# A hybrid decoder layer on one core: seven products in the memory stage, norm rows spread by TensorE, other places for loads, gates and turns

**Profiler page.** One profiled execution on the slowest core, in us unless ns is written; L12 is line 12 of the kernel. 1 busy time (PEld: TensorE's weight loads), 2 busy tenths in 40 slices (PEclk: granted clock), 3 DMA queues, 4 the chain that ended last, 5 costly groups with the idle time before them and its releaser, 6 DMA issues. The chain is left out here.

```text
span 3064.3 us, 37080 instructions
## 1 busy us (share of the span) xinstructions
PE 2556.3 (83%) x16040; PEld 2153.9 (70%) x16040; DVE 1358.3 (44%) x1735; ACT 412.9 (13%) x882; POOL 824.3 (27%) x536
## 2 busy tenths in 40 slices
PE   8999999999999999888987989589666766676555
PEld 7899899999889899888987978488552222222221
DVE  0122001001100074785545455554698857556666
ACT  1122000021000011111100220010100012111111
POOL 0000000000000021233322234222256665665652
PEclk9999999999999999999998999799888877887777
DMA  8876378876847789999999999999999999999997
GB/s 330 275 293 243 138 288 292 305 284 252 329 143 273 260 345 424 425 416 409 403 423 403 396 421 387 422 421 424 399 389 422 422 422 422 422 422 421 422 422 308
DMA packets 126929, 1096.37 MB, mean 358 GB/s; under 512 B 13440, under 2 KB 22064, under 8 KB 28080
## 3 DMA queue, kind: packets, MB, share of 16 engines
q1 hardware_dynamic: 50512, 542.08, 44.9%
q0 software_dynamic: 76256, 551.94, 43.9%
HBM read 1084.52 MB, written 9.44 MB: 357 GB/s over the span
## 5 line engine op out<-in xcount | busy, mean ns | idle before, releaser
L602 PE MATMUL PS<-arena 128*128 128x128 f32 (+1 forms) x13696 | 1851.9, 297 | 93.7 <-DMA arena<-units 77.6
L602 PEld LDWEIGHTS PS<-arena 128*128 128x128 f32 x13696 | 1762.5, 193 | 177.5 <-DMA arena<-units 76.5
L975 PE MATMUL PS<-arena 128*128 128x512 f32 x880 | 500.3, 728 | 292.3 <-DMA arena<-peer_v,arena 277.1
L1400 DVE CUSTOM_DVE_ANT_0 arena<-arena 128x2048 f32<-128x2048 f32 x256 | 586.8, 2292 | 311.9 <-DMA arena<-peer_u,arena 304.2
L975 PEld LDWEIGHTS PS<-arena 128*128 128x128 f32 x880 | 199.5, 236 | 592.5 <-issue 543.1
L567 POOL DMA_INDIRECT arena<-peer_u,arena x256 | 407.6, 1592 | 718.9 <-DVE arena L1400 481.2
L567 POOL DMA_INDIRECT arena<-peer_v,arena x256 | 405.6, 1585 | 542.9 <-DVE arena L1410 321.3
L1410 DVE SCALAR_TENSOR_TENSOR arena<-arena 128x2048 f32<-128x2048 f32 x146 | 343.3, 2351 | 151.0 <-DMA arena<-peer_v,arena 147.4
L992 ACT ACTIVATE arena<-PS 128x512 f32<-128x512 f32 (+2 forms) x154 | 84.5, 549 | 1354.6 <-PE PS L602 1221.0
L1365 ACT ACTIVATE arena<-arena 128x128 f32<-128x128 f32 x110 | 44.2, 402 | 592.2 <-PE PS L975 591.9
L633 PE MATMUL PS<-arena 128*128 128x128 f32 x166 | 32.5, 338 | 90.7 <-DVE arena L1581 34.4
(11 more groups left out here) (190 smaller groups left out, 1080.2 us busy)
## 6 DMA issues: line engine op xcount, KB each, us to landing
arena<-units SPq DMA_DIRECT2D x243, 2048.0 KB
arena<-w_ukv SPq DMA_DIRECT2D x16, 512.0 KB, 12.1
arena<-ln_rows SPq DMA_DIRECT2D x6, 1024.0 KB, 13.9
arena<-ln_rows POOLq DMA_DIRECT2D x4, 1024.0 KB, 19.2
arena<-peer_u,arena POOLq DMA_INDIRECT x256, 23.8
arena<-peer_v,arena POOLq DMA_INDIRECT x256, 24.0
rb_scratch<-arena POOLq DMA_DIRECT2D x1, 3072.0 KB, 37.3
arena<-rb_scratch SPq DMA_DIRECT2D x12, 256.0 KB, 11.8
```

Source lines behind the costliest of these rows:

```text
L602: ins = mm(bank[:, first:first + rhs.shape[1]], lhs, rhs, start=k == 0, stop=k == KT - 1)
L975: ins = mm(Y[c], diag[:, n % 4 * P:(n % 4 + 1) * P], rows[b][:, c * 512:(c + 1) * 512], start=n == first_used[tb], stop=False, skip_group_ ...
L1400: mark(v.tensor_tensor_reduce(rows[b], rows[b], h_tok[tb], 1.0, 0.0, ALU.mult, ALU.add, dots[tb][:, e:e + 1]), dot_done, s + 1)
```

**Starting point.**

- median of 3 runs: 3066.95 us (3064.73 to 3069.41)
- the profiled execution: 3066.08 us, of which the span is 3064.3 us
- busy share of the span: PE 83%, PEld 70%, DVE 44%, POOL 27%, ACT 13%
- moved by DMA: 1096.37 MB, of these 243 units of 2 MB and 512 gathers of 1 MB
- mean granted TensorE clock: 0.921

**Reference program.**

```python
proj = h @ w_in                      # queries, keys, values and gates of both mixers
ya = hgrn2_branch(...) @ w_branch_a  # gated linear recurrence, chunks of 64
yb = dsa_branch(...) @ w_branch_b    # top-64 sparse attention, low-rank keys and values, bias by distance
mix = (sigmoid(gate_a) * ya + sigmoid(gate_b) * yb) @ w_mix_out
h = layer_norm(ALPHA * h + mix, ln1_g, ln1_b)
k, v = mem @ w_ck, mem @ w_cv        # mem: 256 x 2048, both weights 2048 x 2048
h = layer_norm(ALPHA * h + (softmax(h @ w_cq @ k.T * scale) @ v) @ w_co, ln2_g, ln2_b)
# PEER: 8 heads x 16 of 16384 experts for each token, a row of u and a row of v for each (8 KB a row)
y[t] = sum_e gate[t, e] * gelu(h[t] . u[e]) * v[e]
h = layer_norm(ALPHA * h + y, ln3_g, ln3_b)
```

**Modification.** It has seven parts. (1) `CK` and `CV` compute each 256 x 256 piece of keys or values, 2 x 2 blocks of 128, by seven block products (Winograd's form) of 8 matmuls of 128 columns each, in place of eight such blocks' worth: `seven` on PE, sums of the memory (`sum_memory`, once) and of each unit (`sum_weights`) and the last additions (`combine`) on DVE, three copies out of PSUM on ACT (`seven_out`). (2) The norm rows of block 1 and of the last norm come as 24 DMAs of 2 KB (`load_vectors`), are spread by PE with one-row matmuls (`spread_row`) and copied by ACT (`row_out`). (3) `rb_scratch` is written in eight pieces, one after each output of `CK`; `load_bias` waits for `acc_done`, the use of the index scores, in place of `sel_done`, and the rows `kv_g`, `ik_g`, `ik_b` of block 1 are loaded in `CQ`, not in `MIX`. (4) In the sparse stage the gates follow one step behind the queries (`SPARSE`), with the groups' steps at other halves. (5) The turns within `hg_body` and behind it stand elsewhere. (6) `SOON` is 78 in place of 74, so `LATE` is 206, and four more rows are used by DVE ahead of the tail (in a `turn(4)` before the `WB` sums). (7) A seventh row buffer is the region `scores`, for rows from arrival 46 to `LATE` - 18, and the ring's halves open two at a time at `LATE` - 2, `LATE` and `LATE` + 4.

```diff
-SOON = 74
+SOON = 78
+OPEN, SHUT = 46, 18
+SPARSE = (("AQ", 0), ("AQ", 1), ("GB", 0), ("AQ", 2), ("GB", 1), ("AQ", 3), ("GB", 2), ("GB", 3))
+RING_FREE = (LATE - 2, LATE, LATE + 4)
@@ SP
                 else:
-                    sp.wait_ge(sel_done, tb + 1)
+                    if tb == 0:
+                        sp.wait_ge(rb_out, 16 * UPM)
+                    sp.wait_ge(acc_done, groups_before(tb + 1) if tb == 0 else 12)
...
+            def load_vectors(norm):
+                for n in range(2):
+                    for c in range(4):
+                        place = VECTOR_AT[n][c // 2]
+                        sp.dma_start(row_vectors[norm][c % 2][place:place + 1, :],
+                                     ln_rows[2 * norm + n:2 * norm + n + 1, c * 512:(c + 1) * 512]).then_inc(vec_in, 16)
@@ POOL
-            pool.wait_ge(rb_sb, 1)
-            pool.wait_ge(evac_done, evacuated(0, "F", 1))
-            pool.dma_start(rb_scratch, table[0:16, 512:896].unsqueeze(1).to_broadcast([16, P, 384])).then_inc(rb_out, 16)
...
-            pool.wait_ge(evac_done, evacuated(0, "CK", UPM - 1))
+            pool.wait_ge(rb_sb, 1)
+            for n in range(UPM):
+                pool.wait_ge(evac_done, evacuated(0, "CK", n))
+                pool.dma_start(rb_scratch[:, n * 16:(n + 1) * 16, :],
+                               table[0:16, 512:896].unsqueeze(1).to_broadcast([16, 16, 384])).then_inc(rb_out, 16)
@@ PE
+            def product(name, w, x, bank, start):
+                for k in range(KT // 2):
+                    lhs, rhs = (x[:, k, :], w[:, k, :]) if name == "CV" else (w[:, k, :], x[:, k, :])
+                    ins = mm(bank[:, 0:P], lhs, rhs, start=start and k == 0, stop=k == KT // 2 - 1, skip_group_check=True)
+                return ins
+            def seven(name, j):
...
+                product(name, halves(w, 0, 0), halves(mem_t, 0, 0), bank_q, True).then_inc(product_done, 1)
...
+                pe.wait_ge(w_summed, 4 * n + 1)
+                product(name, s1, t1, bank_r, True).then_inc(product_done, 1)
+                pe.wait_ge(part_out, 3 * n + 1)
+                pe.wait_ge(w_summed, 4 * n + 2)
+                product(name, s2, t2, bank_q, False).then_inc(product_done, 1)
+                pe.wait_ge(part_out, 3 * n + 2)
+                pe.wait_ge(w_summed, 4 * n + 3)
+                product(name, s4, halves(mem_t, 1, 1), bank_r, False).then_inc(product_done, 1)
+                pe.wait_ge(part_out, 3 * n + 3)
+                pe.wait_ge(w_summed, 4 * n + 4)
+                product(name, halves(w, 0, 1), t3, bank_q, False).then_inc(product_done, 1)
...
+                product(name, halves(w, 1, 0), halves(mem_t, 1, 0), bank_y, True).then_inc(product_done, 1)
+                pe.wait_ge(combined, 3 * n + 2)
+                product(name, halves(w, 1, 1), t4, bank_q, False).then_inc(proj_done, 1)
@@ ACT
+            def seven_out(name, j):
...
+                for part, (dst, src) in enumerate(((part_1, bank_q), (part_5, bank_r), (part_q, bank_q))):
+                    act.wait_ge(product_done, 6 * n + part + 1)
+                    fn(dst, src[:, 0:P], ACT.Copy).then_inc(part_out, 1)
+                act.wait_ge(proj_done, computed(0, u))
+                act.wait_ge(combined, 3 * n + 3)
+                evacuate(0, name, j, kv_place(name, j, 1, 0), bank_q[:, 0:P])
@@ DVE
+            def sum_weights(name, j):
...
+                for i, (dst, a, b, how, used) in enumerate(((s1, w01, w11, ALU.add, 2), (s2, s1, w00, ALU.subtract, 3),
+                                                            (s4, w10, s2, ALU.subtract, 4), (w01, w00, w01, ALU.subtract, 0))):
+                    if j and used:
+                        dve.wait_ge(product_done, 6 * (n - 1) + used)
+                    mark(v.tensor_tensor(dst, a, b, how), w_summed, 4 * n + i + 1)
+            def combine(name, j, which=(0, 1, 2)):
...
+                    dve.wait_ge(product_done, 6 * n + ready)
+                    dve.wait_ge(part_out, 3 * n + copied)
+                    mark(v.tensor_tensor(kv_place(name, j, f, t), bank[:, 0:P], part, ALU.add), combined, 3 * n + i + 1)
+                if tb == 0:
+                    for j in range(UPM):
+                        if j + 1 < UPM:
+                            sum_weights("CK", j + 1)
+                        combine("CK", j)
+                        if j < 4:
+                            last_steps[j](q)
```

More of the change, by code:

```diff
@@ L78, with sparse_unit @@
 UNITS = U_PQ + UPM
+SPARSE = (("AQ", 0), ("AQ", 1), ("GB", 0), ("AQ", 2), ("GB", 1), ("AQ", 3), ("GB", 2), ("GB", 3))
+def sparse_unit(name, j):
+    return U_AQ + 4 * j + 2 * (name == "GB")
 def units_of(tb):
-    return [u for u in range(UNITS) if tb == 0 or not (U_CK <= u < U_IQ or U_CV <= u < U_CQ)]
+    order = list(range(U_AQ))
+    for name, j in SPARSE:
+        order += [sparse_unit(name, j), sparse_unit(name, j) + 1]
+    order += range(U_WB, UNITS)
+    return [u for u in order if tb == 0 or not (U_CK <= u < U_IQ or U_CV <= u < U_CQ)]
 PLACE = {(tb, u): tb * UNITS + n for tb in range(TB) for n, u in enumerate(units_of(tb))}
@@ L108, in steps_in_order @@
         order += [(tb, name, j) for j in range(4) for name in ("GA", "WA")]
-        order += [(tb, name, j) for j in range(4) for name in ("AQ", "GB")]
+        order += [(tb, name, j) for name, j in SPARSE]
         order += [(tb, name, j) for name in ("WB", "MIX") for j in range(4)]
@@ L161 @@
 ARRIVALS, LATE = arrivals()
+RING_FREE = (LATE - 2, LATE, LATE + 4)
 def row_buffers():
-    count = SLOTS + 2 * RING
+    count = SLOTS + 2 * RING + 1
     held, loads, table = [None] * count, [0] * count, {}
-    taken = [-1] * SLOTS + [LATE] * (2 * RING)
+    last = [PLACE[1, U_PQ + UPM - RING + n] % RING for n in range(RING)]
+    opens = [0] * SLOTS + [RING_FREE[last.index(n // 2)] for n in range(2 * RING)]
+    taken = [-1] * SCORES + [OPEN]
     for n, row in enumerate(ARRIVALS):
-        b = min(range(SLOTS if n < LATE else count), key=lambda i: taken[i])
+        free = [i for i in range(SCORES) if n >= opens[i]]
+        if OPEN <= n < LATE - SHUT:
+            free.append(SCORES)
+        b = min(free, key=lambda i: taken[i])
         table[row] = (b, loads[b], held[b])
@@ L176 @@
 ROWS = row_buffers()
+LAST_SCORES = [row for row in ARRIVALS if ROWS[row][0] == SCORES][-1]
 def group(tb):
@@ L1181, in rows_out, with row_out @@
                 evacuate(tb, name, j, yz[j % 2], bank_of(tb, name, j))
+            def row_out(row, banks):
+                act.wait_ge(lnrow_ps, row + 1)
+                for c in range(4):
+                    fn(spread_rows[row][:, c * 512:(c + 1) * 512], banks[c], ACT.Copy, scale=float(P)).then_inc(lnrow_sb, 1)
             def rstd(tb):
@@ L1754, in trunk @@
                 first_norm(tb)
+                if tb == 0:
+                    combine("CV", 0, (2,))
+                    for j in range(1, UPM):
+                        sum_weights("CV", j)
+                        combine("CV", j)
                 if tb:
```

305 lines of the change are left out of this document (211 added, 94 removed).

**Outcome.** Change in run time: -1.6%.

The changed kernel takes 3016.55 us (median of 4 runs, 3013.55 to 3022.27). The kernel before ran again beside it and has 3065.84 us (median of 4, 3064.52 to 3069.41). The ratio is 0.984, with a 95% interval of 0.982 to 0.9859. That is 49 us less, where 57 were forecast. The profiled execution took 3022.27 us, the longest of the four, and its span is 3020.5 us. So the profiles before and after differ by 43.8 us and not by 49.3; which half of the kernel the other 5.7 us belong to is not shown.

A forecast was written before the change was run, and what follows sets the result against it. PE was taken to bound the first half and DMA bytes the second. First half 32, norm rows 14.8 and holes 10 us sum to 57, so 3066.1 - 57 = 3009 us, range 2988 to 3040.

The forecast's parts named there:

- its own sum: First half: products 21.0, bias rows 8.9 and sparse stage 4, less 2 for stalls, give 32 us (ends 20 and 35).
- What bounds the kernel: PE limits the first half, to about 1080 us; bytes moved by DMA limit block 1 and the expert tail.
- Seven products: `CK` and `CV`: a unit takes 12.51 us instead of 13.82, saving 21.0 us over 16 units before new stalls.
- The 2 us for new stalls: Allowance for late hand-overs from DVE and ACT in the seven products, with 0 and 10 us as ends.
- The write of the bias rows: Near 101.79 us in block 0: PE's wait and lower clock go, 8.9 us; eight pieces stay hidden in `CK`.
- The sparse stage: End of block 0's sparse stage: reordering covers PE's waits; 4 of 4.7 us taken.
- Norm rows: Second half: six 1 MB transfers go, saving 14.8 us; the small ones replacing them are hidden.
- Holes: Six second-half windows with 20.6 us of unused DMA time; half taken, 10 us (ends 0 and 20).
- two of my signs: Expected evidence: DMA share near 1.01 in block 1's sparse-stage window and where the trunk ends.
- The first half alone is passed on: Rival: new waits open holes as large as those removed, so only 32 us are gained, 3034 us; chance 0.17.
- Slower: Rival: 96 uncovered hand-overs between PE and other engines, 0.85 us each, cost 82 us, giving 3091 us; chance 0.02.
- Narrow matmuls: Rival: in `CK` and `CV` unoverlapped weight loads set the pace, a unit takes 21.6 us, total 3155; chance 0.01.

The follow-up runs named there:

- e5: Changed kernel with the norm rows of block 1 and the last norm again as six 1 MB DMAs; 3031.96 us.
- e6: Changed kernel without the seventh row buffer, with all of the ring opened at row `LATE`; 3031.63 us.
- e7_turns_back: Changed kernel with the recurrence's turns of block 1 where they stood before; 3015.48 us.
- e2_first_both: Changed kernel with ACT's copies moved earlier in the first `CK` and first `CV` units, and DVE's additions in the `CK` one; 3005.26 us.
- e9_choice_wait_back: Changed kernel with the bias loads waiting again for the end of the choice of keys (`sel_done`); 3022.15 us.
- e4_bias_write_back: Changed kernel with the 3 MB of bias rows written in one DMA again; 3027.19 us.
- e1_first_ck: Changed kernel with ACT's copies and DVE's additions moved earlier in the first `CK` unit only; 3008.21 us.
- e12_both_and_turns: e2_first_both with the recurrence's turns of block 1 where they stood before, as in e7_turns_back; 3003.46 us.

**Why the prediction was right or wrong.**

The direction, the two halves and most terms were right, and 3016.55 lies in the range of 2988 to 3040. The sum of 3009 promised 7.5 us too much. The first half gave 18.8 us in the profile, below the lower end of 20 that its own sum had.

Between fixed places on PE these 18.8 us divide so: 7.7 up to the first mean (the bias rows; 9.4 if both are counted from the unit before that write, as the changed kernel's profile runs 1.7 us late there), -0.6 from there to the first index scores (474.11 before, 467.07 now; `CK` lies between), 5.7 from there to the start of `CV` (the sparse stage lies there; 833.1 before is an estimate, five units of 13.82 before 902.24), and 6.0 from there to the first gather (`CV`). So the seven products gave 5.4 us where 19 were forecast.

- **What bounds the kernel.** PE bounds the first half: shown, as 28.6 us of added matmuls cost 29.1. The second half was put too simply. "PE's or SP's waits cost nothing as long as some queue has work" holds by its condition, but I did not ask how long the condition holds. 28.6 us in one stage cost 13 to 18, through DVE, whose rows stand behind its waits for PE.
- **Seven products: the failed step.** The 12.51 us of a unit was measured as 12.50. The 2 us for new stalls were 12.4 us of waits (8.86, 2.75 and one of 0.79) and 2.6 + 1.4 us at the lower clock behind the first two, beyond the upper end of 10. The sentence that failed is "ACT's copies of 128 columns take 0.40 us and each has a whole product in the other bank as cover": it prices the copy (0.28 measured) and not its place in ACT's queue. In the first `CK` unit the copies stand behind exponentials that wait for DVE; I followed DVE's queue there, and ACT's only at the later step, where the 0.79 us did appear. DVE's durations were right (1.225 us for 1024 columns, 0.29 for an addition, against 1.22 and 0.36), and so was the memory's and weights' sums' place in its idle time. With the copies moved, the products are worth 18 to 21 us against a forecast of 19.
- **The write of the bias rows:** 8.9 forecast, 9.0 in the timeline and 10.6 in the time. A piece landed after 8.3 us (median of the eight), not 4.7 at most; that is still less than a unit's 12.5.
- **The sparse stage:** 4 us forecast in block 0; 4.1 measured there by undoing it and 5.7 against the kernel before. The 7.0 in the time may hold something in block 1, for which I had given it nothing; that is not shown.
- **Norm rows:** 14.8 forecast, 15.4 measured by the medians and 12.7 in the profiles.
- **Holes:** 10 us forecast for buffers, ring, bias wait and turns together. The buffers and the ring are worth 15.1 alone. The wait for the choice only changed its cause, and its price could not be told from none. The turns gave nothing and made a hole of about 6 us at 1260. Window by window 8.4 us of the holes went, of the 10 forecast, and two of my signs failed: the share at the end of the sparse stage of block 1 and where the trunk ends is 0.83 and 0.87, not 1.01. So the total for the holes was about right because the buffers gave more than I thought and the turns took some back.

Part (6), the four rows used earlier, and the move of `kv_g`, `ik_g` and `ik_b` were not undone by themselves. The parts undone one at a time add up to 9.4 + 10.6 + 15.4 + 15.1 - 1.1 + 7.0 = 56.4 us without the bias wait, more than the 49.3 of all. Undoing a part can also open holes that another part covered; how much of the excess is that and how much is scatter of a few us was not separated.

**The rivals.** "The first half alone is passed on" is refuted by the 25.0 us of the second half, which is far beyond its scatter, and by the 15 us each of e5 and e6. "Slower" had the right mechanism in small: exposed hand-overs with a lower clock behind them, but in three of 96 places. Narrow matmuls are not bound by their weight loads: 12.50 us a unit. By my estimate from the Trainium skill (TensorE: Matmul & The Clock Gate, Back-to-back issue gap), which gives 81 ns a matmul at 128 columns and 131 at 512, it would have been about 20; the trace disagrees for these float32 shapes.

**What to carry to other kernels.**

Price a hand-over by the queue of the engine that makes it: a copy of 0.28 us made PE wait 8.86 because it stood behind another chain's wait, and only in the first unit of a stage. So look at the first unit of a new loop on every engine, not at its steady state. And where a stretch goes by bytes, a pause of another engine is free only as long as the transfers already in flight last (28.6 us more of PE cost 13 to 18 here): ask which queue issues the next one, and what that queue is behind.

**What was not expected of the hardware.**

A steady stream of float32 matmuls of 128 columns costs 0.2234 us each and one of 256 columns 0.432, so halving the columns loses 3% only.

What a pause of PE costs at the lower clock is not a fixed price, even for the same code and the same wait. The 80 instructions behind `CK`'s first wait take 8.94 us at the full pace. In the changed kernel they take 11.54 us; two other executions (the first pair of rows is e7_turns_back, the second e2_first_both):

```profile
286.82 10.89 PE L707 MATMUL PS<-arena 128*128 128x128 f32 x80 [8.87 <-ACT arena L1261]
297.55 0.60 PE L753 MATMUL PS<-arena 128*128 128x128 f32 x4
...
280.58 10.83 PE L707 MATMUL PS<-arena 128*128 128x128 f32 x80 [1.85 <-ACT arena L1264]
291.25 0.60 PE L753 MATMUL PS<-arena 128*128 128x128 f32 x4
```

After a wait of 8.86 to 8.88 us the loss is between 1.7 us (e9_choice_wait_back, 10.65) and 3.0 us (e4_bias_write_back, 11.95), and 1.8 in e7_turns_back. After 1.84 or 1.85 us it is nothing in e1_first_ck and e12_both_and_turns (9.20 us) and 1.7 us in e2_first_both, where the granted clock reads 0.70 in the 4 us behind the wait. This explains most of the scatter of the first half. The changed kernel's profile is 3.7 us behind that of e7_turns_back from the first mean to the gather with the same waits; 0.8 of these lie behind `CK`'s wait, 1.3 behind `CV`'s (60.40 and 59.06 us for 528 instructions) and 1.3 behind the 3.79 us wait at the second norm (12.26 and 10.94 us to the next step).

Executions of one kernel differ by 9 us for the changed kernel (3013.55 to 3022.27), by 12 in e12_both_and_turns and by 18.5 in e9_choice_wait_back, where the four of the kernel before kept within 5.
